# The rest of k over its own 64 rows, and both full score products of a head first

**Trace summary.** One profiled execution on the slowest core, in us unless ns is written; L12 is line 12 of the kernel. 1 busy time (PEld: TensorE's weight loads), 2 busy tenths in 40 slices (PEclk: granted clock), 3 DMA queues, 4 the chain that ended last, 5 costly groups with the idle time before them and its releaser, 6 DMA issues.

```text
span 1201.2 us, 18119 instructions
## 1 busy us (share of the span) xinstructions
PE 1123.0 (93%) x7502; PEld 1032.2 (86%) x7502; DVE 790.0 (66%) x1161; ACT 570.8 (48%) x818; POOL 97.4 (8%) x206
## 2 busy tenths in 40 slices
PE   6979989999999889899999879999989998999996
PEld 5979879999987888799999769999978978999996
DVE  5886668778885666588788774445465657454555
ACT  5765664343345675634334363333435755333342
POOL 3021211011000011110110000000000010000000
PEclk9998999999998999899999979999989989999998
DMA  8542256787773533577877825555543324555551
GB/s 324 195 174 71 71 211 254 289 302 289 284 256 128 213 106 105 194 272 276 321 286 270 345 86 178 178 198 186 179 172 140 131 81 140 176 184 199 179 181 64
DMA packets 38497, 236.84 MB, mean 197 GB/s; under 512 B 4325, under 2 KB 4357, under 8 KB 15248
## 3 DMA queue, kind: packets, MB, share of 16 engines
q1 hardware_dynamic: 26208, 188.76, 44.3%
q0 software_dynamic: 12064, 46.26, 10.1%
q10 hardware_dynamic: 144, 0.67, 0.2%
HBM read 234.58 MB, written 1.10 MB: 196 GB/s over the span
## 4 chain that ended last, share of the span: by engine, by line
PE 84%; DVE 7%; ACT 3%; DMA 3%; issue 2%; SPq 0%; ACTq 0%; DVEq 0%
PE bank L1160 27%; PE bank L1161 26%; PE bank L1162 26%; DMA raw<-in_stream 3%; ACT k_two L615 1%; PE bank L1258 1%; PE bank L1247 1%; PE bank L1246 1%; DVE w_lo L836 1%; DVE tok L878 1%; DVE k_lo L917 1%; DVE h L857 1%; DVE tok L856 1%; PE bank L1209 1%; PE bank L1218 0%
## 5 line engine op out<-in xcount | busy, mean ns | idle before, releaser
L1160 PE MATMUL bank<-a_lo,w_hi 128*128 128x256 f32 x1536 | 439.3, 286 | 1.9 <-DVE a_lo L904 1.9
L1162 PE MATMUL bank<-a_hi,w_hi 128*128 128x256 f32 x1536 | 437.0, 285 | 0.0
L1161 PE MATMUL bank<-a_hi,w_lo 128*128 128x256 f32 x1536 | 437.0, 284 | 0.0
L836 DVE TENSOR_TENSOR w_lo<-raw,w_hi 128x2048 fp32r<-128x2048 f32 x130 | 297.7, 2290 | 179.6 <-ACT w_hi L572 179.3
L572 ACT ACTIVATE w_hi<-raw 128x2048 fp32r<-128x2048 f32 x130 | 248.8, 1914 | 226.4 <-DMA raw<-in_stream 226.1
L1160 PEld LDWEIGHTS bank<-a_lo,w_hi 128*128 128x128 f32 x1536 | 297.2, 194 | 4.9 <-issue 2.9
L1161 PEld LDWEIGHTS bank<-a_hi,w_lo 128*128 128x128 f32 x1536 | 297.3, 194 | 1.9
L1162 PEld LDWEIGHTS bank<-a_hi,w_hi 128*128 128x128 f32 x1536 | 297.0, 193 | 0.0
L1160 PE MATMUL bank<-w_lo,hid_hi 128*128 128x512 f32 x432 | 168.7, 391 | 0.0
L1161 PE MATMUL bank<-w_hi,hid_lo 128*128 128x512 f32 x432 | 168.7, 390 | 0.0
L1162 PE MATMUL bank<-w_hi,hid_hi 128*128 128x512 f32 x432 | 168.0, 389 | 0.0
(11 more groups left out here) (184 smaller groups left out, 1271.4 us busy)
## 6 DMA issues: line engine op xcount, KB each, us to landing
raw<-in_stream SPq DMA_DIRECT2D x178, 1024.0 KB, 4.9
ada_raw<-in_ada POOLq DMA_DIRECT2D x72, 512.0 KB, 5.7
rel_band<-rel_scratch POOLq DMA_DIRECT2D x1, 2048.0 KB, 11.6
cum_row<-cum_scratch POOLq DMA_DIRECT2D x1, 2048.0 KB, 9.1
h<-in_x SPq DMA_DIRECT2D x2, 512.0 KB, 6.4
silu_row<-in_c_row POOLq DMA_DIRECT2D x2, 512.0 KB, 4.9
dil_b<-in_dil_bias POOLq DMA_DIRECT2D x1, 1024.0 KB, 8.0
poolm<-in_pool_mat POOLq DMA_DIRECT2D x1, 1024.0 KB, 11.8
```

What stands on the lines that cost most here:

```text
L836: nc.vector.tensor_tensor(w_lo[:, u % RING, :], raw[:, u % RING, :], w_hi[:, u % RING, :].bitcast(F32), ALU.subtract).then_inc(lo_ready, 2)
L1160: nc.tensor.matmul(dst, l_hi, r_lo, start=start, stop=False)
L1161: nc.tensor.matmul(dst, l_lo, r_hi, start=False, stop=False)
L1162: return nc.tensor.matmul(dst, l_hi, r_hi, start=False, stop=stop)
```

**Old kernel.**

- median of 3 runs: 1207.51 us (1202.45 to 1207.73)
- the profiled execution: 1203.03 us, span 1201.2 us, mean granted clock 0.972
- TensorE matmul (PE) busy: 1123.0 us, 93%
- TensorE weight load (PEld) busy: 1032.2 us, 86%
- VectorE (DVE), ScalarE (ACT), GpSimd (POOL) busy: 790.0, 570.8 and 97.4 us
- chain that ended last, by engine: PE 84%, DVE 7%, ACT 3%, DMA 3%, issue 2%
- score products with k_two (L1246): 96, of which 48 with 256 columns, 14.5 us busy, and 48 with 128, 11.0 us
- score products with k_lo2 (L1247): 48 with 256 columns, 13.8 us, and 48 with 128, 13.7 us

**Task.**

```python
def block(c):
    q0 = c * Q                                            # Q = 128
    qc = lax.dynamic_slice_in_dim(q, q0, Q, axis=2)       # 64 features a head
    cq = lax.dynamic_slice_in_dim(cum, q0, Q, axis=2)
    t = q0 + jnp.arange(Q)
    s = (jnp.einsum('bhqd,bhkd->bhqk', qc, k).astype(jnp.float32) * scale
         + cq[..., None] - cum[:, :, None, :])
    p = masked_softmax(s, key_pos[None, :] <= t[:, None])
    return jnp.einsum('bhqk,bhkd->bhqd', p, v).astype(jnp.float32)
```

**Change tried.** The product with the rest of k reads only the head's own 64 partitions of q_two and k_lo2, where it read all 128 with zeros on the other half. The zeros are no longer written, and ScalarE no longer waits for them. For each head the two products with k_two now come first, then in a fox head the product that adds the causal mask, then the two with k_lo2. Their number and their column counts stay.

```diff
--- before.py
+++ after.py
@@ -315,7 +315,6 @@
         rel_rows_sb = sem("rel_rows_sb")
         rel_stored = sem("rel_stored")
         rel_landed = sem("rel_landed")
-        zeros_ready = sem("zeros_ready")
         pads_ready = sem("pads_ready")
         val_hi = sem("val_hi")
         values_taken = sem("values_taken")
@@ -470,12 +469,6 @@
 
         @block.gpsimd
         def _(pool):
-            def zeros(tiles, before):
-                pool.memset(k_lo2[HD:P, tiles, 0, :].bitcast(F32), 0.0).then_inc(zeros_ready, 1)
-                pool.wait_ge(zeros_ready, before + 1)
-                pool.memset(k_lo2[0:HD, tiles, 1, :].bitcast(F32), 0.0).then_inc(zeros_ready, 1)
-                pool.wait_ge(zeros_ready, before + 2)
-
             def pads(kind):
                 n = 8 if kind == "fox" else 4
                 for part in range(2):
@@ -503,8 +496,6 @@
             pool.dma_start(relt[0:32, :], rel_table).then_inc(pick_landed, 16)
             pool.dma_start(rpick[:, :], rel_pick).then_inc(pick_landed, 16)
             pool.dma_start(bfor[:, :], b_forget).then_inc(bfor_landed, 16)
-            pool.wait_ge(pool_step, 1)
-            zeros(slice(0, 6), 0)
             pool.wait_ge(rel_rows_sb, 1)
             pool.dma_start(rel_dram[:, 0:REL], rrow[:, :]).then_inc(rel_stored, 16)
             pool.wait_ge(rel_stored, 16)
@@ -514,7 +505,6 @@
             scale(*EVEN)
 
             pool.wait_ge(pv_done, EVEN[1])
-            zeros(slice(6, 8), 2)
             modulation_weights(0)
 
             pool.wait_ge(ada_done, ADA_HALF)
@@ -606,8 +596,6 @@
             def stack(key):
                 bank, keys, tile = STACKS[key]
                 act.wait_ge(unit_used, FIRST[key[0]] + key[1] + 1)
-                if keys:
-                    act.wait_ge(zeros_ready, 4 if key[0] == "qk_fox" else 2)
                 two = k_two if keys else q_two
                 for b in range(2):
                     src = ps[bank][HD * b:HD * b + HD, :].rearrange("p (a b) -> p a b", a=2)
@@ -1241,13 +1229,16 @@
                 if i >= 1:
                     pe.wait_ge(logits_ready, i)
                 bank = ps[BANK_S]
-                for t, lo, w in ((1, 0, 256), (0, 256, 128)):
-                    qs = q_two[:, qt_, b, t * P:(t + 1) * P]
-                    nc.tensor.matmul(bank[:, lo:lo + w], qs, k_two[:, kt_, b, 0:w], start=(t == 1), stop=False)
-                    ins = nc.tensor.matmul(bank[:, lo:lo + w], qs, k_lo2[:, kt_, b, 0:w], start=False, stop=(t == 0 and kind != "fox"))
+                tiles = ((1, 0, 256), (0, 256, 128))
+                rows_ = slice(HD * b, HD * b + HD)
+                for t, lo, w in tiles:
+                    nc.tensor.matmul(bank[:, lo:lo + w], q_two[:, qt_, b, t * P:(t + 1) * P], k_two[:, kt_, b, 0:w], start=(t == 1), stop=False)
                 if kind == "fox":
-                    ins = nc.tensor.matmul(bank[:, P:3 * P], ident_r[:, :], tri_r[:, :].unsqueeze(1).to_broadcast([P, 2, P]),
-                                           start=False, stop=True)
+                    nc.tensor.matmul(bank[:, P:3 * P], ident_r[:, :], tri_r[:, :].unsqueeze(1).to_broadcast([P, 2, P]),
+                                     start=False, stop=False)
+                for t, lo, w in tiles:
+                    ins = nc.tensor.matmul(bank[:, lo:lo + w], q_two[rows_, qt_, b, t * P:(t + 1) * P], k_lo2[rows_, kt_, b, 0:w],
+                                           start=False, stop=t == 0)
                 ins.then_inc(scores_done, 1)
 
             def turn_probs(j):
```

**Estimate beforehand.** The prediction took TensorE to bound the kernel, at 93% of the span. It added 8 us for the height steps to 1207.5 us, nothing for half the rows, order or zeros: 1215.5 us, range 1204 to 1223.

**Outcome.** The kernel now needs 0.82% more time.

The change takes 1214.23 us (median of 11 runs, 1211.06 to 1221.21), the kernel before 1205.18 us (median of 11, 1202.45 to 1209.82). The ratio is 1.0082, 95% interval 1.0059 to 1.0104: 9 us slower, with 7.1 to 12.5 us inside the interval. The profiled execution of the change took 1221.21 us, span 1219.4 us, the longest of its 11, so its span is no measure of the change.

What follows compares the result with a forecast made beforehand.

Steps and rivals of the forecast that it cites:

- No gain from half the rows: Score products on TensorE: half-height ones load and stream as many columns, so none of a head's 0.41 us is saved.
- The rival of that prediction: Score products: half-height ones take half their time, saving up to a quarter of 19.7 us, 1202.5 us; faster given 0.09.
- A cost at the passage: TensorE, each head's step from 128 to 64 rows and back: 0.1 to 0.25 us, 5 to 12 us for 48.
- two transposes over 30 rows: Nearby case on TensorE: 0.58 us against 0.42 to 0.46 us for four ordinary steps, so an excursion costs 0.12 to 0.16 us.
- the forecast of 8 us: Amount added to 1207.5 us for the height steps of 48 heads, from an estimate of 5 to 12 us.
- The 1207.5 us that it started from: Time of the kernel before, to which the prediction added 8 us.
- The zeros: GpSimd's writes, off the path: the 2.8 us removed come out of its 5.50 us wait for ScalarE; no gain.
- The order: Score products of each head: reordering alone adds nothing, since the same four weight loads remain.

**Why the prediction was right, and where a step of it was off.**

The main cause: TensorE pays for each passage between products over 128 rows and products over 64 rows, and the change adds one passage down and one up in each of 48 heads, on the engine that bounds the kernel. The time from a head's first score product to the work behind its score products rose from 0.42 to 0.65 us in plain heads and from 0.59 to 0.82 us in fox heads. That is 0.23 us per head, 11 us for 48, and the kernel went from 1205.18 to 1214.23 us, ratio 1.0082 (1.0059 to 1.0104).

- **No gain from half the rows.** The prediction said that a product over half the rows still loads 128 columns and streams as many columns of k. This held. With the pair over 64 rows issued twice in a row, the head's time rose by another 0.23 us, 0.12 us a product, where neighbours over 128 rows had 0.06 to 0.12 us; and a load of 64 rows took 186 ns at the median, one of 128 rows 192 ns. The Trainium skill (TensorE: Matmul & The Clock Gate, LDWEIGHTS) says the same of the load: its time goes by its columns and not by the contraction dimension. The rival of that prediction, half-height products in half the time, is out.
- **A cost at the passage.** This was the term that carried the forecast, and it held. With the order of the change but all products over 128 rows the kernel took 1203.71 us against 1204.93 us of before, so the 64 rows are needed for the loss. With the 64 rows but full and half products alternating, the same 96 half-height products cost 43 us over before, since a head then steps four times; a price per half-height product would have left it at 9 us.
- **What happens at the passage.** In an ordinary stretch each weight load begins with the start of the matmul before its own and so runs ahead of its own (83.36 for the matmul at 83.47, 0.11 us). In the change the load of the first product over 64 rows and that of the first full one behind begin 0.15 us after the start of the matmul before them and together with their own (90.17 and 90.17, 90.54 and 90.54). The overlap is lost twice per head. The Trainium skill (TensorEngine Tiling (Array Packing), Key Properties) says that a change of tiling mode drains TensorE. The two late loads fit that; the drain itself stands in no row.
- **Its size.** The prediction priced a visit to another height from two transposes over 30 rows, 0.12 to 0.16 us, widened that to 0.1 to 0.25 us, and took 8 us for 48 heads, 0.17 us each. A visit measured 0.23 us up to the first product behind, and 0.26 us (plain) to 0.28 us (fox) up to the fourth: the term was too low. One slip is in the working: four ordinary steps at 0.09 to 0.12 us are 0.36 to 0.48 us and not 0.42 to 0.46, so the 0.58 us of that stretch give 0.10 to 0.22 us. And two of these steps follow short products, of 30 columns; a product of 128 columns was followed after 0.06 us in the same kernel (83.59 to 83.65). With 0.06 us for these two the ordinary steps make about 0.35 us and the visit 0.23 us. That is an estimate after the fact, and no run varied the transposes.
- **Some luck in the total.** The visits add up to 11 to 13 us and the kernel lost 9 us (7.1 to 12.5 us); what makes the total the smaller is not shown. So the forecast of 8 us came nearer to the total than its price of a visit was to the measured visit. The 1207.5 us that it started from lay 2.3 us above the median of before over 11 executions, 1205.18 us.
- **The zeros.** They were said to be off the path. With the zeros written and waited for as before, and the products over 64 rows, the kernel took 1215.75 us, ratio 1.0099 (1.0075 to 1.0124), not to be told from the change. Without them GpSimd waited 7.78 us for ScalarE near the start, with them 5.19 us: the time went into a wait that was there anyway.
- **The order.** It was said to add nothing. Alone it made 0.9988 (0.9969 to 1.0007). In fox heads it did shorten the group from 0.59 to 0.53 us, 1 us over 16 heads, which the prediction did not have. The 64 rows by themselves thus cost a fox head 0.29 us, of which the order gave back 0.06 us.
- **The clock.** The sum held no term for the granted clock, and for the change none is needed. The 11 executions of the change had a mean clock of 0.973 at the median, the 13 of before that were measured beside the experiments 0.970; at nearly the same clock, 0.976 and 0.977, the change took 1211.06 us and the kernel before 1202.32 us. It is different with alternating heights, where the distances account for 30.6 us of 43 us and the granted clock of the whole profiled execution was 0.957 where before had 0.972.

**What to carry to other kernels.**

Rows of zeros in a contraction cost nothing on TensorE here: cutting a product from 128 to 64 rows saved nothing per product, and each visit to the lower height cost 0.23 to 0.29 us. Keep one height through a dense stream; where a lower height is needed, put those products next to one another, because behind the first pair a second one cost only 0.23 us, 0.12 us a product. Price such a visit from the starts of the weight loads against the starts of the matmuls, over a stretch that ends a few products behind it, and take for each ordinary step a neighbour with as many columns.

**What the hardware showed that was not expected.**

- The price of a step goes less by its direction than by the product ahead of it. The next product started 0.21 us behind a full product of 256 columns (0.12 us in an ordinary stretch) and 0.15 us behind one of 128 columns (0.06 us). Where the product ahead had itself started together with its load, it was 0.31 and 0.25 us, 0.10 us more. The same 0.10 us appears inside the pair over 64 rows of the change, where no height changes: 0.22 us (90.17 to 90.39) in place of 0.12 us. So a load that lies bare shows in the distance behind it, and distances alone don't say which step it belongs to.
- Alternating is worse than twice a single visit: 0.62 us against 0.23 us per plain head.
- With alternating heights the granted clock of the first stretch of heads was 0.85, with 0.96 in the kernel before; in the last stretch it was 0.95 and 0.89, the other way round. With one visit per head the first stretch had 0.92 and 0.95, with the new order and no visit 0.93. What the clock takes of the 43 us is an estimate, up to 13 us for the first stretch and up to 20 us for the whole, and whether the steps lower it stays open.
- Putting the mask product between the full and the rest products took 0.06 us off a fox head (0.59 to 0.53 us). The cause was not looked for.
